# Casting the odd feed-forward weight slabs anew in every block, with no bf16 copy kept

## The chip, the cores and the metric

The kernel runs on the eight cores of one Trainium2 chip. Each core computes one sequence of the batch by itself; no data passes between cores. The metric is the device time of the slowest core, in microseconds (us), as the median of several runs.

## The reference, cut to what matters

One decoder layer on x of shape (8, 2048, 1024): a norm and an input projection, two parallel recurrences (an S5 branch and an RG-LRU branch) with their gates, a merge, an output projection, a SwiGLU feed-forward with 2816 hidden columns, a gate over per-layer embeddings p, and a final norm. The part that the change touches is the feed-forward:

```
h2 = rms_norm(x, g_ffn)
x = x + (silu(h2 @ w_ffn_gate) * (h2 @ w_ffn_up)) @ w_ffn_down
```

w_ffn_gate and w_ffn_up are float32 in HBM, 1024 x 2816 each; the kernel multiplies in bf16.

## The kernel before

**Tiling.** A core works through its 2048 tokens in four blocks (0 to 3) of 512. All weights lie in HBM in one array of 64 entries (wall), each a slab of 128 x 2048 float32 (1 MB). In SBUF a slab is 128 x 2048 bf16 (512 KB) and sits in one of nine slots (NSLOT, line 24). The feed-forward uses 22 slabs, entry E_FF + c for hidden tile c: the left half of slab c holds the gate columns, the right half the up columns. Per block they are used in the order 0 to 21: slabs 0 to 2 in the steps "ffh", which run the first and then the second half of the tokens (line 1017, matmuls at L1025), slabs 3 to 21 in the steps "ffm", 16 matmuls each through the helper dense (L858). Then follow the twelve down-projection slabs (L1040, L1050), the embedding gate (L1078), and the next block.

**Order.** order() (line 107) gives one list of steps (kind, block, i, j). Every engine walks the whole list and does its own part of each step, so a step's place in the list is its place in each engine's queue. The tables OPENING and BESIDE, written by hand, place the recurrences of the next block beside the matmuls of the current one; in block 3 nothing is left to place there.

**Where a slab comes from.** There are two ways into a slot. A cast is a transfer issued by GpSimd (issue, line 751; the trace has it as L757, slot<-wall) that reads 1 MB of float32 and writes 512 KB of bf16 on the software queue q0. A fetch is issued by SyncE (fetch, line 658; L667, slot<-w_bf) and reads 512 KB of an already converted copy from w_bf, a scratch tensor in HBM, on the hardware queue q1. The copy was stored from the slot after the cast of that slab (put_at, lines 737 to 740; L740, w_bf<-slot), or, for the eleven entries in AHEAD (line 41), made by transfers from wall to w_bf in block 0.

**Which way it is.** Lines 427 to 448 decide. In the order of use, the first slab of an entry outside AHEAD is cast and copied (copied); every later slab of that entry is fetched. LATER (line 40) are the eleven odd feed-forward entries, E_FF + 1, E_FF + 3, ... E_FF + 21. Block 0 only casts them (only_cast), and their copy is made in block 1. So the odd slabs are cast in blocks 0 and 1, copied in block 1, and fetched in blocks 2 and 3.

**When it is issued.** A slot becomes free at the step that last uses the slab in it. A fetch is placed at that step in SyncE's queue. A cast is placed up to four steps later in GpSimd's queue:

```
            begun[n] = min(free + 4, max(used[n] - 1, free))
            cast_at.setdefault(begun[n], []).append(n)
```

Both first wait in slot_free (line 646) until TensorE has used the slab before (L652), and, where that slab was one that is copied out, until the copy has landed (L654). GpSimd's queue also holds the small row-scale operations of every norm (root, L762 and L764: the steps xq, nq, pq, fq), each waiting for a sum from ScalarE, and a multiplication of the S5 branch (L829, step sya). The step list around the output projection of block 3 is: merge 7 (step 846), wo 0, we 0, nq 0, wo 1 (850), we 1, nq 1, ns 0, wo 2, we 2, nq 2, ns 1, nt 0, wo 3 (859), nt 1, we 3, nq 3, ns 2 (863), ns 3, ffh (865), where wo is the projection of a tile of 128 tokens, nq its norm's sum and scale, ns the scaling and nt the transpose.

TensorE waits for a slab in slab() (line 836), for its cast or its fetch alike.

Of the kernel before, what the change touches and what calls it, by code (L numbers as in the profile page):

```python
# [39 lines left out]
LATER = tuple(range(E_FF + 1, E_DN, 2))  # L40
# [334 lines left out]
def build_nc():  # L375
# [51 lines left out]
    copy_of, copied, copies, put_at, only_cast = {}, {}, [0] * NSLOT, {}, []  # L427
    for key, n in slab_of.items():
        entry = slabs[n][0]
        if entry in LATER and key[1] == 0:  # L430
            only_cast.append(n)
        elif entry >= 0 and entry not in copy_of and entry not in AHEAD:
            copies[slot_at[n]] += 1
            copy_of[entry] = (slot_at[n], copies[slot_at[n]])
            copied[n] = entry
# [1278 lines left out]
```

## Time and profile before

| | us |
|---|---|
| median of 3 runs | 1106.66 (1103.04 to 1107.26) |
| the profiled execution, its own time | 1102.95 |
| its span on the slowest core (core 5 of 8) | 1101.4 |
| spans of all cores | 1096.7 to 1101.4 |
| TensorE busy in the span | 991.8 (90%) |
| GpSimd busy in the span | 145.4 (13%) |
| software queue q0 | 40.80 MB written, 25.0% of the 16 DMA engines' time |
| hardware queue q1 | 159.21 MB, 45.2% |

Times in the rows count from the start of the span. A line number is that of the kernel; PE is the matmul, PEld the weight load, DVE VectorE, ACT ScalarE, POOL GpSimd, SP SyncE, and SPq its DMA issues. "us to landing" of a DMA issue runs from its issue to the arrival of its last byte.

### The profile page before, as it was taken

Reading aid. Unit: us, or ns where it says so; the run is one execution under the profiler, and the core shown is the slowest. Engines: PE = TensorE matmul, PEld = TensorE weight load, DVE = VectorE, ACT = ScalarE, POOL = GpSimd, SP = SyncE. Lnnn points to the kernel's source line nnn. Section 1 sums busy time; section 2 is a strip of 40 time slices with the busy share of each in tenths; the row PEclk is TensorE's granted clock in tenths of the full one; section 3 lists DMA queues with packets and bytes.
Section 4 is the critical chain, followed back from the end, with each engine's and each line's share of the span. In section 5 each row is a group of like instructions: output and inputs, shape, how many; then the busy total and the mean of one; then the engine's idle time right before and its main releaser. Section 6 shows DMA issues by size and latency. Waiting matters only on the chain.

```text
span 1101.4 us, 18751 instructions; the slowest of 8 cores (1096.7 to 1101.4 us)
## 1 busy us (share of the span) xinstructions
PE 991.8 (90%) x6016; PEld 483.9 (44%) x6016; DVE 653.2 (59%) x988; ACT 524.8 (48%) x754; POOL 145.4 (13%) x278
## 2 busy tenths in 40 slices
PE   1737959998998989999999999999999999999995
PEld 1224424553443444456444444464444444644442
DVE  4798876526785674856685556647865563411145
ACT  3465664336656463246676552256773432311124
POOL 5110322211111220020011110010000110100011
PEclk9866969999999999999999999999999999999998
DMA  9999899999997629759985649745444477455431
GB/s 203 217 186 169 131 135 241 250 194 226 192 178 230 200 101 285 224 121 235 230 236 154 201 133 276 262 118 189 137 132 146 152 228 249 134 193 154 115 106 77
DMA packets 75839, 202.07 MB, mean 183 GB/s; under 512 B 24416, under 2 KB 26592, under 8 KB 75744
## 3 DMA queue, kind: packets, MB, share of 16 engines
q1 hardware_dynamic: 63216, 159.21, 45.2%
q0 software_dynamic: 11952, 40.80, 25.0%
q8 instruction: 52, 0.85, 0.3%
q10 hardware_dynamic: 576, 0.85, 0.3%
q14 instruction: 43, 0.35, 0.1%
HBM read 203.62 MB, written 43.78 MB: 225 GB/s over the span
## 4 chain that ended last, share of the span: by engine, by line
PE 71%; DVE 10%; issue 8%; ACT 7%; DMA 2%; POOL 1%; DVEq 0%; SPq 0%; ACTq 0%; POOLq 0%
PE ps L858 40%; PE ps L1040 7%; PE ps L1050 5%; PE ps L1013 5%; PE ps L1078 4%; PE ps L1025 4%; PE ps L865 2%; DMA x_res<-x 2%; DVE lcx L1444 2%; PE ps L1062 1%; PE ps L970 1%; ACT hm L1092 1%; PE ps L965 1%; ACT L1092 1%; PE ps L890 1%
## 5 line engine op out<-in xcount | busy, mean ns | idle before, releaser
L858 PE MATMUL ps<-h,slot 128*128 128x512 bf16 x1216 | 269.0, 379 | 0.1
L858 PE MATMUL ps<-hm,slot 128*128 128x512 bf16 x896 | 224.6, 402 | 13.9 <-ACT hm L1092 4.6
L858 PEld LDWEIGHTS ps<-h,slot 128*128 128x128 bf16 x1216 | 118.4, 98 | 142.4 <-issue 1.7
L858 PEld LDWEIGHTS ps<-hm,slot 128*128 128x128 bf16 x896 | 90.1, 102 | 130.6 <-issue 38.6
L1580 DVE TENSOR_TENSOR hid<-ftmp,ps 128x512 bf16<-128x512 f32 x88 | 59.0, 683 | 131.3 <-ACT ftmp L1092 68.7
L1092 ACT ACTIVATE hid<-ps,hcol 128x512 f32<-128x512 f32 x58 | 39.7, 687 | 101.9 <-PE ps L858 101.8
L1040 PE MATMUL ps<-slot,hid 128*128 128x512 bf16 x384 | 87.5, 384 | 0.0
L1092 ACT ACTIVATE ftmp<-ps 128x512 f32<-128x512 f32 x88 | 51.2, 596 | 63.7 <-PE ps L858 55.7
L1444 DVE SCALAR_TENSOR_TENSOR lcx<-a2r,colp_sb,lcx 128x512 f32<-128x512 bf16 (+1 forms) x96 | 74.5, 776 | 10.3
L762 POOL TENSOR_SCALAR rcol<-stat 128x1 f32<-128x1 f32 x79 | 21.9, 277 | 382.1 <-ACT hid L1220 138.5
L1050 PE MATMUL ps<-slot,hid 128*128 128x512 bf16 x320 | 72.3, 379 | 0.0
L757 POOL DMA_DIRECT2D slot<-wall x64 | 35.6, 559 | 270.8 <-PE ps L858 200.4
L1092 ACT ACTIVATE hm<-ps,hcol 128x512 f32<-128x512 f32 x48 | 31.5, 685 | 75.5 <-PE ps L890 44.7
L1557 DVE SCALAR_TENSOR_TENSOR hid<-hid,ps 128x512 f32<-128x512 f32 x48 | 32.6, 684 | 57.0 <-PE ps L858 56.8
L1078 PE MATMUL ps<-slot,h 128*128 128x512 bf16 x256 | 60.5, 379 | 1.5 <-DVE ftmp L1606 1.1
L858 PE MATMUL ps<-A,slot 128*128 128x512 bf16 x256 | 59.5, 379 | 0.0
L1013 PE MATMUL ps<-slot,hid 128*128 128x512 bf16 x256 | 57.5, 379 | 0.9 <-DVE hid L1551 0.5
L1040 PEld LDWEIGHTS ps<-slot,hid 128*128 128x128 bf16 x384 | 37.6, 99 | 45.4 <-issue 2.3
L1220 ACT ACTIVATE hid<-x_res 128x1024 bf16<-128x1024 f32 x32 | 33.7, 1054 | 43.4 <-DVE x_res L1564 25.9
L1585 DVE TENSOR_TENSOR x_res<-x_res,ps 128x512 f32<-128x512 f32 x32 | 21.9, 685 | 48.2 <-PE ps L1050 48.2
L1576 DVE SCALAR_TENSOR_TENSOR xnf<-x_res,rcol,gB 128x1024 bf16<-128x1024 f32 x32 | 41.0, 1281 | 15.5 <-POOL rcol L764 15.5
L858 PE MATMUL ps<-w,slot 128*128 128x512 bf16 x192 | 47.0, 379 | 1.0 <-ACT w L1092 1.0
(204 smaller groups left out, 1371.8 us busy)
## 6 DMA issues: line engine op xcount, KB each, us to landing
slot<-w_bf SPq DMA_DIRECT2D x185, 512.0 KB, 5.1
slot<-wall POOLq DMA_DIRECT2D x63, 512.0 KB, 14.7
w_bf<-slot SPq DMA_DIRECT2D x52, 512.0 KB, 10.8
x_res<-x SPq DMA_DIRECT2D x16, 512.0 KB, 10.7
out<-x_res SPq DMA_DIRECT2D x15, 512.0 KB, 7.3
w_bf<-wall POOLq DMA_DIRECT2D x11, 512.0 KB, 20.2
stmp<-x SPq DMA_DIRECT2D x10, 512.0 KB, 6.0
gB<-gains SPq DMA_DIRECT2D x8, 512.0 KB, 10.1
```

What stands on the lines that cost most here:

```text
L757: e.dma_start(out=slots[slot_at[n]][:, 0:size], in_=src[:, 0:size]).then_inc(dcast[slot_at[n]], 16)
L858: mm = e.matmul(bank, lhsT=w[:, c0 + k * step:c0 + k * step + 128], rhs=rhs(k), start=(k == 0), stop=(k == kt - 1))
L1013: mm = e.matmul(bank[:, hf * 512:(hf + 1) * 512], lhsT=blk(hid, k)[:, i * 128:(i + 1) * 128], rhs=w[:, (k % 4) * 512:(k % 4 + 1) * 512], s ...
L1025: mm = e.matmul(bank[:, i * 256:(i + 1) * 256], lhsT=w[:, q * 1024 + k * 128:q * 1024 + (k + 1) * 128], rhs=blk(h2, k)[:, i * 256:(i + 1) ...
L1040: mm = e.matmul(bank, lhsT=blk(hid, k)[:, tt * 128:(tt + 1) * 128], rhs=w[:, (k % 4) * 512:(k % 4 + 1) * 512], start=(k == 0), stop=False)
L1050: mm = e.matmul(bank, lhsT=blk(hid, k)[:, j * 128:(j + 1) * 128], rhs=w[:, (k % 4) * 512:(k % 4 + 1) * 512], start=False, stop=(k == 21))
L1078: e.matmul(half, lhsT=blk(h2, k)[:, i * 128:(i + 1) * 128], rhs=w[:, (k % 4) * 512:(k % 4 + 1) * 512], start=(k == 0), stop=False)
L1092: e.activation(out=out, in_=in_, func=func, **kw).then_inc(drained_by(group), 1)
L1220: e.activation(out=gate_tmp(0).bitcast(BF16), in_=xr_tile(j), func=AF.Square, accum_out=stat[:, w:w + 1]).then_inc(nq_a, 1)
L1444: e.scalar_tensor_tensor(out=acc if k < 3 else xcb[i % 2], in0=ub[:, k:k + TB], scalar=col(C_CONVW + 8 * k + i), in1=acc, op0=ALU.mult, op ...
L1576: e.scalar_tensor_tensor(out=xnf[:, (j % 2) * D:(j % 2 + 1) * D], in0=xr_tile(j), scalar=rcol[:, w:w + 1], in1=gB[:], op0=ALU.mult, op1=AL ...
L1580: e.tensor_tensor(out=blk(hid, i), in0=F(i % 2), in1=bank_of(("fu", b, i)), op=ALU.mult).then_inc(drained_by(("fu", b, i)), 1)
```

## The change

```
@@ build_nc @@
     for key, n in slab_of.items():
         entry = slabs[n][0]
-        if entry in LATER and key[1] == 0:
+        if entry in LATER:
             only_cast.append(n)
         elif entry >= 0 and entry not in copy_of and entry not in AHEAD:
             copies[slot_at[n]] += 1
```

key[1] is the block. In the kernel after, the odd feed-forward slabs of all four blocks are only_cast. No entry of w_bf is written or read for them. Block 0 is as before. In block 1 they were cast before as well, at the same places of the queue, and the eleven copies that followed fall away. In blocks 2 and 3, eleven fetches each become eleven casts each. The slots, the order of the steps and the way of every other slab stay as they are.

## Rows read from the trace of the kernel before

**Rows 1.** The span in 40 slices: TensorE's and the DMA engines' busy share, in tenths.

```profile
PE   1737959998998989999999999999999999999995
...
DMA  9999899999997629759985649745444477455431
```

**Rows 2.** The chain that ended last, shares of the span by engine.

```profile
PE 71%; DVE 10%; issue 8%; ACT 7%; DMA 2%; POOL 1%; DVEq 0%; SPq 0%; ACTq 0%; POOLq 0%
```

**Rows 3.** Windows of blocks 1, 2, 3: busy us (count), clock, DMA share, GB/s.

```profile
412.00:640.00 228.00, 225.74 (x1284) 110.42 (x1283) 143.84 (x222) 121.14 (x172) 25.14 (x52) 1.00 0.76 213
640.00:885.00 245.00, 242.92 (x1352) 117.72 (x1351) 151.47 (x229) 124.60 (x176) 18.61 (x39) 1.00 0.54 167
885.00:1090.00 205.00, 201.08 (x1024) 97.15 (x1022) 74.71 (x86) 55.56 (x86) 14.63 (x36) 1.00 0.50 161
```

**Rows 4.** Waits of TensorE's matmuls from 494 us on: us, times, longest.

```profile
PE ps L1025 <- ACT h L1092: 1.5, 1, 1.5
PE ps L890 <- DVE lcx L1444: 1.2, 2, 0.7
```

**Rows 5.** DMA in block 1 (412 to 640 us): queues, then issues by tile.

```profile
q1 hardware_dynamic: 20956, 42.20, 58.6%
q0 software_dynamic: 1728, 6.03, 17.0%
...
slot<-wall POOLq DMA_DIRECT2D x11, 512.0 KB, 9.5
w_bf<-slot SPq DMA_DIRECT2D x11, 512.0 KB, 8.0
```

**Rows 6.** Waits in block 1 for a copy to land: SyncE's queue, then GpSimd's.

```profile
SPq L654 <- DMA w_bf<-slot: 20.5, 3, 7.3
```

```profile
POOL slot L757 <- DMA w_bf<-slot: 16.8, 2, 9.7
```

**Rows 7.** Casts of block 1: the pair at 494.50; the one at 529.62; core 6's all.

```profile
DMA to landing us min/median/max: 9.6/11.0/12.4
...
DMA to landing us min/median/max: 6.8/6.8/6.8
...
DMA to landing us min/median/max: 8.2/11.6/15.4
```

**Rows 8.** GpSimd in order of time: start, us, instruction, idle before it.

```profile
704.29 2.06 POOL L829 TENSOR_TENSOR stmp<-w,dtab 128x512 f32<-128x512 bf16 x2 [39.90 <-DVE s_bf L1527]
...
733.48 0.55 POOL L764 TENSOR_TENSOR rcol<-rcol,cst 128x1 f32<-128x1 f32 x1
...
941.91 0.55 POOL L764 TENSOR_TENSOR rcol<-rcol,cst 128x1 f32<-128x1 f32 x1
945.02 0.19 POOL L762 TENSOR_SCALAR rcol<-stat 128x1 f32<-128x1 f32 x1 [2.57 <-ACT hid L1220]
...
952.74 0.55 POOL L764 TENSOR_TENSOR rcol<-rcol,cst 128x1 f32<-128x1 f32 x1
```

**Rows 9.** The chain of waits in block 3's feed-forward: start, us, what.

```profile
951.57 3.65 PE ps L1025 x32
...
963.24 65.61 PE ps L858 x304
```

**Rows 10.** TensorE in order of time in block 2's feed-forward.

```profile
733.71 2.78 PE L1025 MATMUL ps<-h,slot 128*128 128x256 bf16 x24 [0.28 <-ACT a2r L1092]
...
751.98 3.63 PE L858 MATMUL ps<-h,slot 128*128 128x512 bf16 x16
```

**Rows 11.** Windows, columns as in rows 3: block 1's feed-forward, then two of block 3.

```profile
494.00:585.00 91.00, 89.54 (x532) 45.75 (x532) 62.48 (x113) 63.10 (x86) 7.94 (x13) 1.00 0.90 228
...
939.00:949.00 10.00, 10.00 (x54) 4.76 (x52) 6.00 (x5) 3.85 (x7) 1.67 (x5) 1.00 0.01 2
...
968.00:1028.00 60.00, 60.00 (x279) 27.20 (x278) 11.68 (x17) 10.75 (x18) 0.62 (x1) 1.00 0.50 151
```

**Rows 12.** DMA landing in the opening (2 to 200 us): casts, then transfers wall to w_bf.

```profile
DMA to landing us min/median/max: 6.7/15.4/32.4
```

```profile
w_bf<-wall POOLq DMA_DIRECT2D x11, 512.0 KB, 20.2
```

More of the change, by code:

```diff
@@ L429, in build_nc @@
         entry = slabs[n][0]
-        if entry in LATER and key[1] == 0:
+        if entry in LATER:
             only_cast.append(n)
```

## Prediction

> **What bounds the kernel now.** I read the 40 slices first. They split the span in two: up to about 350 us the DMA engines are full and TensorE has gaps; after that TensorE is busy nine tenths or more and DMA is not full [rows 1]. The change leaves block 0 as it is, so the first part cannot move. The chain that ended last is TensorE's for 71% [rows 2]. Then I took windows by block, because a share over the whole span hides this: TensorE is busy 225.7 of 228 us in block 1, 242.9 of 245 in block 2, 201.1 of 205 in block 3, all at the full granted clock of 1.00 (2.4 GHz), while the DMA share is 0.76, 0.54 and 0.50 [rows 3]. Idle TensorE time in blocks 1 to 3 is thus 2.3 + 2.1 + 3.9 = 8.3 us. Last I looked at what its matmuls waited for from 494 us on, where the first copied slab of block 1 stands: eight rows, 5.6 us together, of which the two longest are shown, and none names a DMA [rows 4]. So slabs are never late in the part that changes. The question is whether a slab becomes late.
>
> **Part 1: eleven copies of block 1 fall away.** The block has eleven copies of 512 KB [rows 5]. The hardware queue took 58.6% of 228 us, 133.6 us, for 42.20 MB, or 3.17 us a MB and 1.66 us for each 512 KB (0.524 MB); eleven copies are 18.3 us of the DMA engines' time, and the block's share falls from 0.76 to about 0.68. Their issues leave SyncE's queue. Two waits for copies to land go with them, 20.5 us on SyncE and 16.8 us on GpSimd [rows 6]; what is late next there is the use of the slab before, which frees the slot. All of this is cover, not path: behind those waits stand fetches and casts for which TensorE does not wait. From below it is worth 0; from above, if each gap of TensorE in block 1 were a DMA in disguise, 2.3 us. I take 0, since no row names a DMA.
>
> **Part 2: 22 fetches leave SyncE's queue and 22 casts enter GpSimd's.** The software queue took 17.0% of 228 us, 38.8 us, for eleven casts and one half-size transfer (11.5), so 3.37 us a cast [rows 5]. Against 1.66 for a fetch that is 1.7 us more each, 18.8 us more in each of blocks 2 and 3. Their DMA shares become (0.54 x 245 + 18.8) / 245 = 0.62 and (0.50 x 205 + 18.8) / 205 = 0.59. Both stay under the 0.76 of block 1 before, where casts of the same slabs made nobody wait. In the densest stretch of block 3, 968 to 1028 us, the share is 0.50 [rows 11]; nine casts in place of fetches add 15 us, 0.75, against 0.90 in block 1's feed-forward [rows 11]. On GpSimd each costs about 0.6 us of a queue that is busy 18.6 of 245 us and 14.6 of 205 [rows 3]. Cost on the path: 0, as long as no cast is late. SyncE's other transfers (activations in and out, the S5 rows) only gain room in its queue; they meet fuller engines, by the shares above, and I take 0 for that too.
>
> **Part 3: is any cast late?** The price of a cast in time is its landing. Block 1 shows it at a DMA share of 0.90: a pair issued together landed after 9.6 and 12.4 us, a single one after 6.8; of all cores' casts there the slowest took 15.4 (core 6, median 11.6) [rows 7]. Now the lead of each new cast, which is its use less its issue.
> - Block 3, slab 1, is the tight one. Its place is step 850, behind the row scale of nq 0, which ends at 941.91 + 0.55 = 942.5 [rows 8]; the fetch before stood at 846 and was done by then, since the DMA engines are idle (0.01) from 939 to 949 [rows 11]. It is used as second slab of the first ffh: 951.57 + 16 x 3.65 / 32 = 953.4 [rows 9]. **Lead 10.9 us.**
> - Slab 3, issued right behind it (943.1), is used at 963.24: 20 us.
> - Slabs 5 and 7 (step 863) stand behind nq 3, which ends at 953.3 [rows 8]. A slab of ffm takes 65.61 / 304 x 16 = 3.45 us [rows 9], so slab 5 is used at 963.24 + 2 x 3.45 = 970.1: 16.8 us. Slab 7: 23 us.
> - Slabs 9 to 21: GpSimd has nothing to do between them, so each is issued when its slot frees, as the fetch was. Slot to slot there are eight slabs between, 8 x 3.45 = 27.6 us.
> - Block 2: slabs 1 and 3 (step 643) stand behind the multiplication that ends at 706.4 and ahead of nq 0; slab 1 is used one slab into the half-token steps, after 733.7, over 20 us later [rows 8, 10]. Slab 5 stands behind nq 3, 734.0, and is used as third of ffm, at 751.98: 17.9 us [rows 8, 10]. The later ones have more, since block 2 spreads its slabs with the work beside.
>
> Only slab 1 of block 3 has a lead within the span of landings. At 9.6 us it is 1.3 us early. At 12.4 it is 1.5 us late, at 15.4 it is 4.5 late; both ends for the range. I take 0: it is the first of its pair, and the engines are empty when it starts, which is nearer to the 6.8 of the single cast. Behind these casts on GpSimd stand the next row scales. The pair ends near 943.7, and nq 1 begins at 945.02 [rows 8], so nothing waits. The waits of the casts for their slots hold nobody: in the feed-forward no row scale stands between them.
>
> **Weighing a rule.** Beside block 1's casts VectorE was busy 62.5 of 91 us [rows 11], and they still landed within 6.8 to 12.4 on this core [rows 7]; where the tight cast would run it is busy 6.0 of 10 us [rows 11], much the same. So the rows give no lateness from it, and the sum stays at 0. The Trainium skill (SBUF — State Buffer, section SBUF: two separate sides) warns that while VectorE runs a two-port mode, GpSimd is locked out of their shared ports and cannot write descriptors, so a transfer of its queue looks blocked. By that rule the tight cast would be late as in the first rival, and the sum 1.5 to 4.5 us instead of 0; block 1's casts bear it out only weakly.
>
> **The sum.** 0 (copies) + 0 (DMA time, under cover) + 0 (lateness) on the profiled 1102.95 us (span 1101.4 and 1.55 around it). That execution lies 3.7 us under the median of the three runs, 1106.66; no change in the sum carries over to the median: **1106.7 us**. A difference under 0.5%, 5.5 us, is what a measurement of this kernel can't tell from none.
>
> **Rivals.**
> - **The tight cast is late alone.** It decides from a landing of 10.9 us on. For it: both of the pair's 9.6 to 12.4 and the 15.4. Against it: those landed with the engines 0.90 busy. Price 1.5 to 4.5 us: 1108.2 to 1111.2. Chance 0.17.
> - **The software queue slows as in the opening (slower).** There casts landed after a median of 15.4 us, up to 32.4, and transfers to w_bf after 20.2 [rows 12]. At 20.2 the block 3 slab 1 is 9.3 us late and block 2's slab 5 is 2.3 late; slab 5 of block 3, with its use moved by 9.3, is in time: 11.6 us, 1118.3. It decides from 16.4 us on. Against it: it needs full engines, and blocks 2 and 3 have shares near 0.6. Chance 0.07.
> - **The relief of block 1 counts (faster).** The gaps of TensorE there close: 2.3 us, 1104.4. For it: two waits for copies, 37 us, are gone. Against it: no matmul waits for a DMA. Chance 0.08. To be over 0.5% faster it would have to close two thirds of all 8.3 us of gaps in three blocks.
> - **The change doesn't do what it says.** The test is on the entry alone, and the place of a cast follows from the same list, so hardly; 0.01, with a time of 1106.7.
>
> **How the numbers follow.** Forecast 0.67. The tight cast and the relief stay within 0.5% but for their edges. Slower by over 0.5%: the opening's case, 0.07, and a part of the tight cast, 0.02: 0.09. Faster: 0.03. Same: 0.88. The range starts from the spread of the runs, 1103.0 to 1107.3: less the relief of 2.3 below, plus the 4.5 of the tight cast above, 1101 to 1112.
>
> **What would show it.** In the profile after: 22 more slot<-wall issues (85 of 512 KB), 22 fewer slot<-w_bf, 11 fewer w_bf<-slot; q0 at about 25.0% + 22 x 3.37 / 1101.4, 31.7%; the waits for copies in block 1 gone; no wait of TensorE named after slot<-wall; DMA shares near 0.68, 0.62, 0.59. Slab 1 of block 3 should land before the first ffh reaches it; a gap of TensorE in the ffh steps of block 3 would mean the first rival. Wrong would be casts that land after more than 16 us in blocks 2 and 3, or row scales that come later on GpSimd.

## The result, and the profile after

The kernel after takes 1107.2 us in the median of 20 runs, the kernel before 1105.1 us in the median of 20. The ratio is 1.0019, with a 95% interval of 1.0011 to 1.0027: some 2 us slower, inside what I had called no change. In some executions, whatever the kernel, the cores of one die show a lower granted clock and the time is longer: ratios leave these out, and of the four runs in which all were of this kind (the kernel after again, and the first runs of both early DRAINs and of the copies kept) only the end and the other die are read. The profiled execution of the kernel after took 1107.5 us, 4.6 us more than that of before. It matters which of these microseconds belong to the change.

First the DMA engines. These are the two queues over the whole span, from the page of the kernel after:

```profile
q1 hardware_dynamic: 58464, 141.91, 40.5%
q0 software_dynamic: 15120, 52.34, 30.9%
```

And the windows of blocks 1 to 3, with the columns of [rows 3]:

```profile
412.00:640.00 228.00, 223.90 (x1269) 109.15 (x1268) 144.39 (x222) 120.53 (x171) 25.94 (x52) 1.00 0.68 186
640.00:885.00 245.00, 243.03 (x1364) 118.13 (x1363) 151.50 (x229) 125.09 (x175) 23.75 (x49) 1.00 0.62 169
885.00:1090.00 205.00, 203.22 (x1035) 98.28 (x1034) 73.89 (x86) 55.98 (x86) 21.01 (x48) 1.00 0.59 159
```

The DMA shares, next to last in each row, are those forecast: 0.68, 0.62, 0.59. TensorE is as full as before. (A few matmul records can be missing, so its busy time is good to about 1%.)

Now the tight cast. GpSimd in order of time around it, then its pair's landing:

```profile
944.69 0.55 POOL L764 TENSOR_TENSOR rcol<-rcol,cst 128x1 f32<-128x1 f32 x1
945.19 1.16 POOL L757 DMA_DIRECT2D slot<-wall  x2
947.81 0.19 POOL L762 TENSOR_SCALAR rcol<-stat 128x1 f32<-128x1 f32 x1 [1.46 <-ACT hid L1220]
...
DMA to landing us min/median/max: 6.3/7.2/8.2
```

The first of the pair is down at 945.2 + 6.3 = 951.5. On the eight cores the earlier of the two landed after 5.1 to 7.0 us. The next row scale on GpSimd is not held up. All casts of block 3 on this core:

```profile
DMA to landing us min/median/max: 5.5/7.4/12.7
```

Over blocks 2 and 3 and all eight cores they landed after 4.9 to 12.7 us, while every lead of the prediction but that of block 3's slab 1 is 16.8 us or more. The chain of waits on this core:

```profile
443.88 30.32 PE ps L858 x140
...
954.34 3.65 PE ps L1025 x32
...
966.02 65.61 PE ps L858 x304
```

The slab is used at 954.34 + 1.83 = 956.2, so the lead is 11.0 us and the slab is there 4.7 us early. The two outer rows are the best measure of the body; I call their starts the two marks. From the start of the piece of 140 matmuls in block 1's merge to the start of the 304 in block 3's feed-forward it is 522.14 us. In the kernel before the second mark is at 963.24 [rows 9], and its chain has the first at

```profile
441.09 30.32 PE ps L858 x140
```

which makes 522.15. **From block 1's merge to block 3's feed-forward the two kernels agree within 0.1 us** on the six cores whose chain shows both marks. All that the change does to casts, fetches, copies and DMA shares lies between these marks, or in the 66 us of matmuls behind them, which have the same length as well. From the second mark to the start of GpSimd's closing DRAIN, shown below, it is 130.5 us in both (963.24 to 1093.7, 966.02 to 1096.5).

So where do the 2 us come from? Not from ahead of the marks: the first stands at 436.4 to 441.1 us over the cores of before and at 438.1 to 443.9 after, in a part where nothing was changed, and it moves as much between two executions of the kernel after (core 6: 443.9 here, 436.9 in its run again below). What is left is the end. Behind the last normalisation every engine passes a closing DRAIN and a barrier. The rows of the line that holds them, for the kernel before, as start range in us behind the duration in ns:

```profile
L455 POOLq EVENT_SEMAPHORE  x2: 17/17/17, 1101.2 to 1101.3; - x2
L455 POOLq DRAIN  x1: 7451/7451/7451, 1093.7 to 1093.7; - x1
L455 SPq DRAIN  x1: 7/7/7, 1098.5 to 1098.5; - x1
```

and for the kernel after:

```profile
L455 POOLq EVENT_SEMAPHORE  x2: 17/17/17, 1105.8 to 1105.9; - x2
L455 POOLq DRAIN  x1: 9249/9249/9249, 1096.5 to 1096.5; - x1
L455 SPq DRAIN  x1: 7/7/7, 1101.3 to 1101.3; - x1
```

SyncE has seen its last output land and could go at 1098.5 us. GpSimd's DRAIN starts at 1093.7 and takes 7.45 us, to 1101.2, and the barrier opens right then. After the change the same DRAIN takes 9.25 us, 1.80 more. From the start of the last VectorE instruction to the end of the span it is 6.95 to 7.01 us on the eight cores of before and 8.77 to 8.82 on those of after. The span of before held this in plain view, 2.7 us between the landing of the last output and the end of the DRAIN, and I had read past it.

**The theory (A):** GpSimd's closing DRAIN grows with the transfers that the program has put on the software queue. There were 83 of them before (64 casts to slots, 4 of p, 11 to the copies, 4 small ones) and 105 after; 1.80 / 22 = 82 ns each. Rivals: the casts cost something in the blocks (B), or the difference is the drift of the opening (C).

### The profile page after: what moved, and what is told of

The parts are those of the page before. It is cut to its first block, busy times and chain, and to the rows that moved or that the text cites. A ratio compares the mean times of both kernels' runs of the same rounds, so it can differ in the third digit from the quotient of the medians.

```text
span 1106.0 us, 18696 instructions; the slowest of 8 cores (1100.3 to 1106.0 us)
## 1 busy us (share of the span) xinstructions
PE 990.1 (90%) x6016; PEld 483.0 (44%) x6016; DVE 652.7 (59%) x988; ACT 524.7 (47%) x754; POOL 158.0 (14%) x300
## 3 DMA queue, kind: packets, MB, share of 16 engines
q0 software_dynamic: 15120, 52.34, 30.9%
## 4 chain that ended last, share of the span: by engine, by line
PE 71%; DVE 10%; issue 8%; ACT 7%; DMA 2%; POOL 1%; DVEq 0%; SPq 0%; ACTq 0%; POOLq 0%
PE ps L858 40%; PE ps L1040 6%; PE ps L1050 5%; PE ps L1013 5%; PE ps L1078 4%; PE ps L1025 4%; DMA x_res<-x 2%; PE ps L865 2%; DVE lcx L1444 2%; PE ps L1062 1%; PE ps L970 1%; ACT hm L1092 1%; PE ps L965 1%; ACT L1092 1%; PE ps L890 1%
## 5 line engine op out<-in xcount | busy, mean ns | idle before, releaser
L858 PE MATMUL ps<-hm,slot 128*128 128x512 bf16 x896 | 221.8, 398 | 13.6 <-ACT hm L1092 4.6
L757 POOL DMA_DIRECT2D slot<-wall x86 | 47.7, 556 | 365.7 <-PE ps L858 296.0
```

The source lines that it names most:

```text
L757: e.dma_start(out=slots[slot_at[n]][:, 0:size], in_=src[:, 0:size]).then_inc(dcast[slot_at[n]], 16)
L858: mm = e.matmul(bank, lhsT=w[:, c0 + k * step:c0 + k * step + 128], rhs=rhs(k), start=(k == 0), stop=(k == kt - 1))
```

## The experiments

All ratios are to the kernel before, run beside it on the same chip.

**The kernel after, again.**

> The kernel after itself, on the chip of the other runs of this call. Theory A (the whole difference is GpSimd's DRAIN at the end of the program, which took 7451 ns before and 9249 ns after, 82 ns for each of the 22 added software-queue transfers): ratio to before 1.0016, and the DRAIN is 9.25 us again. Rival B (the casts load the DMA engines and slow something in blocks 1 to 3): the same ratio, but the stretch from block 1's merge to the end of block 3's matmuls is longer by some 2 us than before. Rival C (the first 20 runs differed by the drift of the opening alone): ratio within 1.0000 plus or minus 0.0005.

The DRAIN took 9.247 us, the end 8.75 to 8.83 us on all eight cores, and the stretch between the marks was 522.2 us on the three cores of the other die that show both. That is against B, which wanted some 2 us more between the marks; C is not the whole, since the end repeats to 0.1 us on every core.

**The DRAIN taken early.** GpSimd has nothing to do between the issue of p in block 3 and the next row scale.

```
                 for k in cast_at.get(n, []):
                     issue(k)
+                if kind == "ffm" and b == NB - 1 and i == 21:
+                    e.drain()
```

On the kernel after:

> The kernel after, with one more DRAIN on GpSimd in block 3, right behind the issue of the per-layer input (near 1022 us, where GpSimd has nothing to do for 11 us). Theory A, if a DRAIN settles what the software queue has issued so far: the new DRAIN takes about 9 us in the middle of block 3, that at the end well under 1 us, and the end is set by the landing of the last output instead: 4.5 us less than the kernel after, ratio to before 0.9975. If the DRAIN costs the same each time whatever was settled: the one at the end stays at 9.2 us, ratio 1.0016 or more. Rival B and C: the end of the program plays no part, ratio as the kernel after.

On the kernel before:

> The kernel before with the same added DRAIN in block 3. Theory A: the new one takes about 7.4 us, that at the end under 1 us, 2.8 us less than before, ratio 0.9975, and so the same time as the kernel after with its early DRAIN: with the end taken out, the change costs nothing. Rival B: the kernel after with the early DRAIN stays 2 us behind this one.

Both again, on another chip:

> The kernel before with the added DRAIN in block 3, again, on another chip, since the comparison of the first was disturbed. Its trace had the added DRAIN at 7.6 us in the middle and 0.65 us at the end, and 4.3 us from the last VectorE instruction to the end in place of 7.0. Theory A: 2.7 us less than before, ratio 0.9976.

> The kernel after with the added DRAIN, again. Its trace had 9.2 us in the middle, 0.65 at the end, and 4.3 us to the end in place of 8.8. Theory A: as the kernel before with the same DRAIN, ratio 0.9976, so the change costs nothing once the end is out of the way. Rival B (the casts cost something in the blocks): 0.9995.

The added DRAIN in the second trace of the kernel before, then the closing one:

```profile
L834 POOLq DRAIN  x1: 7504/7504/7504, 1025.2 to 1025.2; - x1
...
L455 POOLq DRAIN  x1: 646/646/646, 1096.5 to 1096.5; - x1
```

The cost moves with the DRAIN: 7.5 us in the middle of block 3 (7.5 to 7.7 over the cores), where it ends at 1032.7, ahead of the next row scale at 1037.3, and 0.65 us at the end. In the kernel after the added one took 9.2 us and the closing one the same 0.65. From the last VectorE instruction to the end it is 4.3 to 4.6 us in both kernels, in place of 7.0 and 8.8; that is now the landing of the last output. The kernel before with the early DRAIN measures 0.9972 (0.9962 to 0.9982), 1103.4 us, as forecast. The kernel after with it measures 0.9989 (0.9973 to 1.0005), 1104.3 us. These two ratios are 0.0017 apart, nearly the whole of what the change had cost (0.0019); the intervals overlap, but by them alone rival B would still stand. Two other measures decide against it. The traces have marks 522.1 to 522.2 us apart in both kernels, and the same end. And the mean span of all eight cores, which scatters less than the slowest core, is 1098.1 us in 11 executions of the kernel before with the early DRAIN and 1098.3 in 10 of the kernel after with it: 0.2 us more, with a 95% interval of -0.4 to 0.8, where B wanted some 2. In the kernel before as it was this mean is 1100.9 (25 executions), so the early DRAIN gives back 2.7 us, as the end in the traces says.

**The price is by the transfer, not by the byte.** 22 transfers of 16 rows by 64 numbers, added on GpSimd to the kernel before in blocks 2 and 3:

```
+                if kind == "ffm" and b >= 2 and (i % 2 == 1 or i == 20):
+                    e.dma_start(out=wb_d[next(tiny)][0:16, SLOT:SLOT + 64], in_=wall_d[0][0:16, 0:64]).then_inc(dtiny, 16)
```

> The kernel before with 22 more transfers on the software queue in the feed-forwards of blocks 2 and 3, each of only 16 rows of 64 numbers. Theory A with the price by the number of transfers: DRAIN 9.25 us, ratio 1.0016, the whole of the change's cost with hardly a byte moved. With the price by descriptors or bytes (32 packets in place of 144 each): DRAIN about 7.85 us, ratio 1.0004. Rival B (bytes of the casts slow the blocks): ratio 1.0000.

The ratio is 1.0026 (1.0012 to 1.0040): the change's whole cost, with 0.05 MB more on the queue and no slab cast anew, and marks 522.1 to 522.2 us apart. The closing DRAIN:

```profile
L455 POOLq DRAIN  x1: 9187/9187/9187, 1100.2 to 1100.2; - x1
```

**44 of them**, two at each place:

> The kernel before with 44 tiny transfers on the software queue in the feed-forwards of blocks 2 and 3, 127 in all. The kernel with twice the casts also had 127, and its DRAIN at the end took 8.2 us where the count gave 11.05. If the count alone sets the price: 11.05 us here, ratio 1.0033. If there is a bound near 105 to 127 (a ring that starts anew): about 8.2 us here too, ratio 1.0007.

The DRAIN took 10.98 us and the ratio is 1.0032 (1.0020 to 1.0045). So up to 127 transfers there is no bound by count.

**Eleven fewer.** LATER is made empty, so the odd slabs are cast and copied in block 0 and fetched from then on.

```
-LATER = tuple(range(E_FF + 1, E_DN, 2))
+LATER = ()
```

> LATER is empty: the odd slabs are cast and copied in block 0 and fetched in blocks 1 to 3, eleven software-queue transfers fewer than before (72 in place of 83). Theory A, 82 ns for each: the DRAIN at the end takes 7.45 - 0.90 = 6.55 us, and the end comes 0.9 us sooner after the last output. Against it stand eleven more stores of 512 KB in the feed-forward of block 0; on the whole ratio 0.999 to 1.003. If the DRAIN does not follow the count: 7.45 us.

The DRAIN is 6.555 us, as forecast, and the end 6.1 us. But the ratio is 1.0126 (1.0107 to 1.0145), where I had allowed 1.003. The first mark stands at 450.1 to 458.8 us on its cores: with eleven stores more in block 0, where the DMA share from 200 to 412 us is 0.92 on the slowest core (0.83 in the kernel before), some 10 us and more are lost ahead of it; behind it the marks are 522.1 to 522.2 us apart. The chain that ended last has 12% of the span in landings of w_bf<-slot there, where that of before has none in view. Copies are not free everywhere; in block 1 they are.

All counts together:

| software-queue transfers | kernel | closing DRAIN, us |
|---|---|---|
| 72 | copied in block 0 | 6.555 |
| 83 | before | 7.451 |
| 105 | after; copies kept | 9.249; 9.250 |
| 105 | before and 22 tiny | 9.187 |
| 127 | before and 44 tiny | 10.984 |
| 127 | after and 22 of 1 MB | 8.207 |

The steps are 81.5 ns from 72 to 83 and 81.7 ns from 83 to 105. The tiny ones cost 79 and 80 ns each. The last row does not fit; it is taken up below.

**The copies of block 1 kept**, to have part 1 apart from part 2:

```
-        if entry in LATER:
+        if entry in LATER and key[1] != 1:
```

> The kernel after, but the eleven copies of block 1 are still stored (and never read): the casts of blocks 2 and 3 alone. My part 1 (the copies are cover, worth 0): the same time as the kernel after, ratio 1.0016 to before, DMA share of block 1 back at 0.76, the DRAIN at 9.25 us. If the relief of block 1 had been worth its upper bound: 2.3 us slower than the kernel after, ratio 1.0037.

> The casts of blocks 2 and 3 with the copies of block 1 kept, again. The same as the kernel after: ratio 1.0017, DRAIN 9.25 us; if the relief of block 1 counts, up to 1.0037.

The second run has 1.0013 (1.0001 to 1.0026), block 1's DMA share at 0.75, marks 522.1 to 522.2 us apart, and the DRAIN at 9.25. Whether the eleven copies are stored makes no difference that shows.

**The tight pair issued later.** The casts of block 3's slabs 1 and 3 are placed with those of 5 and 7, behind nq 3:

```
             begun[n] = min(free + 4, max(used[n] - 1, free))
+            if n in (slab_of[("ff", NB - 1, 1)], slab_of[("ff", NB - 1, 3)]):
+                begun[n] = step_of[("wo", NB - 1, 3)] + 4
```

> The kernel after, with the casts of block 3's slabs 1 and 3 placed behind the row scale of nq 3, together with those of slabs 5 and 7, so issued about 10.8 us later. The lead of slab 1 falls from 10.9 to 0.1 us, that of slab 3 to 9 us. If lead less landing (5.1 to 7.0 us for the first of the pair in the trace of after) is what counts: TensorE waits 5 to 7 us in the first ffh, less what it idles there anyway (0.9 us), ratio to the kernel after 1.004 to 1.006, to before 1.006 to 1.008. If there is slack that I don't see: less.

TensorE's wait, on core 5:

```profile
PE ps L1027 <- DMA slot<-wall: 7.3, 1, 7.3
```

On the eight cores it is 5.4 to 7.7 us, so lead less landing is what counts. The ratio is 1.0112 (1.0095 to 1.0129), more than the 1.006 to 1.008 I had written. The marks are 529.8 to 532.4 us apart, 7.6 to 10.2 more than the 522.2, so beside the wait the cores lost 1.3 to 2.7 us more. The windows of core 5, during the wait and behind it, tell most of it:

```profile
953.00:960.00 7.00, 0.00 (x0) 0.00 (x0) 1.28 (x1) 0.00 (x0) 2.17 (x4) 0.71 0.69 114
...
960.10:963.40 3.30, 3.25 (x21) 2.42 (x22) 0.00 (x0) 0.00 (x0) 0.00 (x0) 0.59 1.04 155
```

TensorE stands idle in the wait while the granted clock falls (0.71 over these 7 us), and it is 0.59 over the 3.3 us behind it, mostly the lower level (1.2 of 2.4 GHz). On most cores the 16 half-token matmuls there take 3.57 us, against 1.83 in the kernel after (half of 3.65): 1.7 us lost to the clock. Here the late slab cost its lateness and then the clock.

**The opening's crowd in blocks 2 and 3.** Ahead of each of the 22 new casts GpSimd issues a transfer of the same slab to a scratch copy that nobody reads:

```
                 for k in cast_at.get(n, []):
+                    entry = slabs[k][0]
+                    if n > dn_steps[11] and entry in LATER:
+                        e.dma_start(out=wb_d[...][:, 0:SLOT], in_=wall_d[entry]).then_inc(dmore, 16)
                     issue(k)
```

> The kernel after, with a transfer of 1 MB from the weights to a scratch copy that nobody reads ahead of each of the 22 new casts, on the same queue: the opening's crowd brought to blocks 2 and 3. Theory A: DRAIN 9.25 + 22 x 0.082 = 11.05 us, and that alone adds 1.8 us to the kernel after. My rival of the software queue: the casts land behind the added ones, in 12 to 15 us in place of 7; slab 1 of block 3 (lead 10.9 us) is then late by 1 to 5 us, the others (16.8 us and more) are in time. Ratio 1.0032 without lateness, up to 1.008 with it.

The ratio is 1.0478 (1.0462 to 1.0494), 52 us. I had forecast landings of 12 to 15 us; in block 3, from 970 us on, the casts to slots had

```profile
DMA to landing us min/median/max: 23.0/41.0/44.4
```

For slab 1 of block 3, the one that I had called late by 1 to 5 us, TensorE waited 1.6 us. The slabs behind it, which I had called in time, were the costly ones. TensorE's waits from 494 us on name them, where the kernel after has no row of TensorE that names a DMA:

```profile
PE ps L862 <- DMA slot<-wall: 36.0, 13, 4.8
```

The DMA share in block 3's feed-forward, 968 to 1028 us, is at 1.0, where the kernel after has 0.70. The waits for slabs come to 37.6 of the 52 us; the granted clock, 0.98 and 0.96 over the windows of blocks 2 and 3 in place of 1.00, adds to them. By the prices of the prediction the 66 us of this feed-forward would need some 80 us of the engines' time (ten casts and ten added transfers at 3.37, nine fetches at 1.66), an estimate. So I read it that transfers pile up once the engines are full, and the wait grows from slab to slab; no run shows the order in which the queue is served. My slower rival was a real mechanism, and twice the casts are enough for it. The closing DRAIN took 8.2 us and not 11.05. The 127 tiny ones exclude a bound by their number; that one exists by packets (18,288 on the queue here, 15,120 in the kernel after, 13,360 with the 44 tiny ones) was not tried, and stays open.

## Why the prediction was right, and the step that it missed

**Part 1, copies worth 0: right.** The eight rows of waits that it rests on add up to 5.7 us and not 5.6, which changes nothing. The waits for copies are gone from block 1, and the run with the copies kept shows the relief bought nothing. The DMA times per transfer held: 0.68 was forecast and measured, and 0.75 with the copies, against 0.76.

**Part 2, DMA time under cover: right in the blocks.** Shares as forecast; the densest stretch came to 0.70 where I had 0.75; q0 came to 30.9% where I had 31.7%, as a cast took 3.2 us of the engines' time in blocks 2 and 3 (14.9% of 245 us and 17.8% of 205, less 0.7% and 0.9% before, by 11) and not 3.37. The body is unchanged to 0.1 us.

**Part 3, the tight cast: right, with room.** The lead of 10.9 us measured 11.0. I took the landing nearest to the single cast's 6.8 since the engines are empty there; it was 5.1 to 7.0, so 4 to 6 us of slack. The later placement shows what the same pair costs without this lead: 8 to 10 us. The warning of the Trainium skill (SBUF — State Buffer, section SBUF: two separate sides), weighed in the prediction, did not come true in this case: 22 added casts, landed after 4.9 to 12.7 us, none late. Whether VectorE ran such a mode beside them no run shows.

**The step that failed** stands in part 2: "Cost on the path: 0, as long as no cast is late", where each cast had been priced on GpSimd at 0.6 us of an idle queue. The instruction is indeed hidden. But each also adds 0.082 us to the closing DRAIN, which sets the end. The sum should read 22 x 0.082 = +1.8 us. The answer stayed "same" because the term is small, not because it was seen. That the forecast of 1106.7 us lies so near the measured 1107.2 is luck: the median of three runs that it started from was 1.6 us above that of twenty, 1105.1, and the missing term is 1.8 us. The question to ask was how the span of before ends: the last output has landed at 1098.5, the end is at 1101.4.

The Trainium skill (VectorE: DVE Perf Modes, section The DRAIN you can't avoid) puts the DRAINs that come from a program's preamble and postamble at about 12 ns, constant, on all five engines. The closing DRAINs here stand on a line of the kernel, and may be of another kind; whoever prices them by that figure goes wrong. In the kernel before SyncE's takes 7 ns, but ScalarE's 117, VectorE's 1,395, TensorE's 4,075 and GpSimd's 7,451; GpSimd's goes from 6,555 to 10,984 over the runs, and is 646 once an earlier DRAIN has settled the queue. For these the measurement decides.

Why a DRAIN costs this, whether it walks finished descriptors or does something else, no run shows. Shown is that it is paid once for the transfers issued so far, by their number save in the one run with 22 more of 1 MB, and that one paid while GpSimd is idle hides it.

## What to carry to other kernels

Count the transfers on the software queue and look at GpSimd's closing DRAIN: where it ends after the last output has landed, each transfer costs time at the end however well it was hidden, and a DRAIN placed in an idle stretch of GpSimd's queue near the end takes that back (2.7 us of 7.0 here, 0.3% for one line). For a transfer moved to another queue, work out the lead of each and set it against the landing under the load at that very moment; here one lead of 22 was the only one near it. Spare DMA share is no linear margin: at 0.70 the casts landed after a median of 6.1 us, at 1.0 after 41.

## What the runs showed of the hardware that I had not expected

- GpSimd's DRAIN takes 0.65 us plus 82 ns for each software-queue transfer since the last one (72 to 105 transfers; 79 to 80 ns for tiny ones, up to 127).
- With the same number of transfers but 22 more of 1 MB it took 8.2 us, less than with tiny ones (11.0).
- A wait of TensorE of 5 to 8 us was followed by matmuls of about twice the length (3.57 us for 16 in place of 1.83) for some 3.3 us, at a granted clock of 0.59 on core 5.
